# Softmax probabilities turned by a product with a diagonal of one over the row sums, instead of scaled and transposed

## The edit

In both stages VectorE computes one over the row sums and no longer scales the probabilities. Pool (after multiplying by the gates in the sparse stage) writes a 128 x 128 diagonal matrix for each head and kind of keys, the identity times the reciprocal of each row, in two alternating buffers; it waits until the unit two before has been turned. TensorE turns the unscaled exponentials by a float32 product with that diagonal in place of a transpose against the identity. In the hybrid stage Pool's splits of the later weight units are placed between the diagonals.

```diff
--- before.py
+++ after.py
@@ -1210,6 +1210,8 @@
         self.next = len(K.W.units)
 
         self.st = [(K.small[:, 64 * u:64 * u + 4], K.small[:, 64 * u + 16:64 * u + 20]) for u in range(4)]
+        self.rc = K.sig("recip", 8)
+        self.dg = K.yT.rearrange("p k t -> p (k t)")[:, 0:1024].rearrange("p (b i t) -> p b i t", b=2, i=4)
         self.mx3, self.den3 = [K.small[:, at:at + 16].rearrange("p (m h) -> p m h", m=2) for at in (320, 336)]
 
     def bank(self, j):
@@ -1336,7 +1338,7 @@
             for x in range(2):
                 for c in range(m + 1):
                     at = (x * (m + 1) + c) * P
-                    t = pe.tr(b[:, at:at + P], self.S[:, h, x, c * P:(c + 1) * P], K.ident)
+                    t = pe.mm(b[:, at:at + P], self.S[:, h, x, c * P:(c + 1) * P], self.dg[:, w % 2, 2 * r + x, :])
         t.then_inc(self.tr.h, 1)
 
     def values(self, pe, w):
@@ -1474,7 +1476,7 @@
                 self.keep(dve, (12, 15).index(j))
         for i in range(14):
             if 1 < i < 10:
-                self.probs(dve, i - 2)
+                self.inverse(dve, i - 2)
             if i > 5:
                 w = i - 6
                 dve.wait_ge(*self.oh(w))
@@ -1575,22 +1577,21 @@
         dve.turn()
         dve.redneg(m22, self.S[:, 2 * u:2 * u + 2, :, 0:nk], ALU.max).then_inc(self.mx.h, 1)
 
-    def probs(self, dve, w):
-        m, u = w // 4, w % 4
-        nk = P * (m + 1)
+    def inverse(self, dve, w):
+        _, den = self.st[w % 4]
+        dve.wait_ge(*self.ex(w))
+        dve.e.reciprocal(den, den).then_inc(self.rc.h, 1)
+
+    def probs(self, pool, w):
+        K, m, u = self.K, w // 4, w % 4
         _, den = self.st[u]
         d22 = den.rearrange("p (h x) -> p h x", h=2)
-        dve.wait_ge(*self.ex(w))
-        dve.mark(dve.e.reciprocal(den, den))
-        dve.turn()
-        dve.mark(dve.tt(d22, d22, self.gate[:, m, 2 * u:2 * u + 2, 1:3], ALU.mult))
-        dve.turn()
-        for r in range(2):
-            h = 2 * u + r
-            for x in range(2):
-                s = self.S[:, h, x, 0:nk]
-                t = dve.ts(s, s, den[:, 2 * r + x:2 * r + x + 1], None, ALU.mult)
-        t.then_inc(self.pr.h, 1)
+        pool.wait_ge(*self.rc(w))
+        pool.mark(pool.tt(d22, d22, self.gate[:, m, 2 * u:2 * u + 2, 1:3], ALU.mult))
+        pool.turn()
+        if w > 1:
+            pool.wait_ge(*self.tr(w - 2))
+        pool.tt(self.dg[:, w % 2], bc_mid(K.ident, 4), bc(den, P), ALU.mult).then_inc(self.pr.h, 1)
 
 
 
@@ -1606,6 +1607,8 @@
             if j == 2:
                 pool.wait_ge(*self.gt(0))
                 self.pw[1].load(pool)
+        for w in range(8):
+            self.probs(pool, w)
         self.down.pool(pool)
         self.exit.pool(pool)
         W.lo_pool(pool, self.next + 5)
@@ -2364,6 +2367,8 @@
         n = 16
         self.s1, self.mx, self.ex, self.pr, self.tr, self.pta, self.pv, self.oh, self.ol = [
             K.sig(x, n) for x in ("scores", "rowmax", "exps", "probs", "turned", "pta", "pv", "oh", "ol")]
+        self.rc = K.sig("recip", 16)
+        self.dg = K.yT.rearrange("p k t -> p (k t)")[:, 0:512].rearrange("p (b r t) -> p b r t", b=2, r=2)
         self.ga, self.gs = sg("hy_gatt", 8), sg("hy_gsig", 1)
         self.datt = Down(K, T1, "w_proj_att_2", self.oT, 8, lambda k: self.ol(8 + k))
         self.mm, self.ma, self.mh, self.ml = [sg("hy_" + x, 8) for x in ("mm", "ma", "mh", "ml")]
@@ -2630,7 +2635,7 @@
         for r in range(2):
             for c in range(m + 1):
                 at = (r * (m + 1) + c) * P
-                t = pe.tr(K.ps[4 + w % 2][:, at:at + P], self.S[:, w % 4, r, c * P:(c + 1) * P], K.ident)
+                t = pe.mm(K.ps[4 + w % 2][:, at:at + P], self.S[:, w % 4, r, c * P:(c + 1) * P], self.dg[:, w % 2, r, :])
         t.then_inc(self.tr.h, 1)
 
     def values(self, pe, w):
@@ -3046,16 +3051,18 @@
         dve.turn()
         dve.redneg(mx, S, ALU.max).then_inc(self.mx.h, 1)
 
-    def probs(self, dve, w):
-        nk = P * (w // 8 + 1)
+    def inverse(self, dve, w):
         _, den = self.st[w % 4]
         dve.wait_ge(*self.ex(w))
-        dve.mark(dve.e.reciprocal(den, den))
-        dve.turn()
-        for r in range(2):
-            s = self.S[:, w % 4, r, 0:nk]
-            t = dve.ts(s, s, den[:, r:r + 1], None, ALU.mult)
-        t.then_inc(self.pr.h, 1)
+        dve.e.reciprocal(den, den).then_inc(self.rc.h, 1)
+
+    def probs(self, pool, w):
+        K = self.K
+        _, den = self.st[w % 4]
+        pool.wait_ge(*self.rc(w))
+        if w > 1:
+            pool.wait_ge(*self.tr(w - 2))
+        pool.tt(self.dg[:, w % 2], bc_mid(K.ident, 2), bc(den, P), ALU.mult).then_inc(self.pr.h, 1)
 
 
 
@@ -3081,9 +3088,11 @@
         self.dssd.pool(pool)
         for j in range(8):
             W.lo_pool(pool, self.u2 + j + 6)
-        W.lo_pool(pool, self.u3 + 5)
-        for j in range(8):
-            W.lo_pool(pool, self.u3 + j + 6)
+        W.lo_pool(pool, self.u3 + self.EARLY + 5)
+        for w in range(16):
+            self.probs(pool, w)
+            if w in self.LATE:
+                W.lo_pool(pool, self.u3 + self.EARLY + self.LATE.index(w) + 6)
         self.datt.pool(pool)
         W.lo_pool(pool, self.down.u + 5)
         self.down.pool(pool)
```

## The program it belongs to

```python
def masked_softmax(s, mask):
    ...
    return p / jnp.maximum(jnp.sum(p, -1, keepdims=True), 1e-30)

def nsa_attention(q, gates, kc, vc, k_slc, v_slc, k_win, v_win):
    ...
        p = masked_softmax(s.reshape(B, G, R, Q_BLOCK, -1), mask.reshape(B, G, R, Q_BLOCK, -1))
        o_slc = jnp.einsum("bgrtm,bgtmd->btgrd", p.astype(vs.dtype), ...
    ...
        p = masked_softmax(s, mask)
        o_win = jnp.einsum("bgrts,bsgd->btgrd", p.astype(vwb.dtype), vwb)
        return gb[..., 0:1] * o_cmp + gb[..., 1:2] * o_slc + gb[..., 2:3] * o_win

def dsa_branch(q, c_kv, q_idx, k_idx, w_idx, kv_norm_w, w_uk, w_uv):
    ...
        p = jax.nn.softmax(s, axis=-1).astype(sel.dtype)
```

## Baseline

| what | before |
|---|---|
| median of 3 runs (lowest, highest) | 3259.66 us (3236.47, 3263.28) |
| profiled execution: time, span | 3230.96 us, 3228.8 us |
| granted TensorE clock, mean | 0.979 |
| TensorE busy | 3092.2 us, 96% |
| VectorE busy | 1808.6 us, 56% |
| ScalarE busy | 1524.9 us, 47% |
| Pool busy | 902.4 us, 28% |
| chain that ended last | TensorE 81%, VectorE 11%, ScalarE 4% |

### Profiler output for the unedited kernel

One profiled execution on the slowest core, in us unless ns is written; L12 is line 12 of the kernel. 1 busy time (PEld: TensorE's weight loads), 2 busy tenths in 40 slices (PEclk: granted clock), 3 DMA queues, 4 the chain that ended last, 5 costly groups with the idle time before them and its releaser, 6 DMA issues.

```text
span 3228.8 us, 63976 instructions
## 1 busy us (share of the span) xinstructions
PE 3092.2 (96%) x27302; PEld 2965.1 (92%) x27302; DVE 1808.6 (56%) x3058; ACT 1524.9 (47%) x2581; POOL 902.4 (28%) x478
## 2 busy tenths in 40 slices
PE   8999999999899999998999999999999999998999
PEld 8998899998688999998898989989988999997898
DVE  5556555547765645446567644454455547547554
ACT  5444454543422544436656545444444445444453
POOL 3321132331333332322221313322222322322232
PEclk9999999999899999999999999999999999999999
DMA  7552355554201555644342436535432554551353
GB/s 241 195 173 85 118 193 173 194 193 162 99 3 35 174 193 176 196 162 138 113 163 95 155 111 203 196 127 180 159 123 87 190 178 144 187 178 65 118 192 135
DMA packets 133387, 484.54 MB, mean 150 GB/s; under 512 B 14959, under 2 KB 17151, under 8 KB 132399
## 3 DMA queue, kind: packets, MB, share of 16 engines
q1 hardware_dynamic: 131120, 470.25, 43.5%
q0 software_dynamic: 1984, 10.19, 1.0%
HBM read 479.34 MB, written 1.05 MB: 149 GB/s over the span
## 4 chain that ended last, share of the span: by engine, by line
PE 81%; DVE 11%; ACT 4%; issue 2%; POOL 1%; DMA 0%; SPq 0%; DVEq 0%; ACTq 0%; POOLq 0%
PE ps L185 80%; DVE lo L162 2%; ACT hi L182 1%; DVE sq L162 1%; ACT arena L182 1%; DVE tmp L170 1%; PE ps L193 1%; DVE yT L170 1%; DVE arena L170 1%; DVE arena L162 1%; ACT L182 1%; POOL small L162 1%; DVE hl L170 0%; DVE xT L162 0%; POOL lo L162 0%
## 5 line engine op out<-in xcount | busy, mean ns | idle before, releaser
L162 POOL TENSOR_TENSOR lo<-raw,hi 128x1024 fp32r<-128x1024 f32 x271 | 689.6, 2545 | 1675.4 <-ACT hi L182 1675.4
L182 ACT ACTIVATE hi<-raw 128x1024 fp32r<-128x1024 f32 x814 | 852.9, 1052 | 420.7 <-PE ps L185 310.8
L185 PE MATMUL ps<-hh,lo 128*128 128x256 f32 x3696 | 1020.8, 279 | 0.0
L185 PE MATMUL ps<-hh,hi 128*128 128x256 f32 x3456 | 963.3, 282 | 24.8 <-ACT arena L182 8.9
L162 DVE TENSOR_TENSOR lo<-raw,hi 128x1024 fp32r<-128x1024 f32 x543 | 705.2, 1303 | 476.4 <-ACT hi L182 459.3
L185 PE MATMUL ps<-hl,hi 128*128 128x256 f32 x3456 | 929.1, 279 | 0.4 <-DVE hl L162 0.4
L185 PEld LDWEIGHTS ps<-hh,lo 128*128 128x128 f32 x3696 | 701.1, 190 | 0.0
L185 PEld LDWEIGHTS ps<-hh,hi 128*128 128x128 f32 x3456 | 656.5, 190 | 33.6 <-ACT arena L182 12.3
L185 PEld LDWEIGHTS ps<-hl,hi 128*128 128x128 f32 x3456 | 641.1, 190 | 0.7 <-DVE hl L162 0.6
L185 PE MATMUL ps<-hfh,lo 128*128 128x256 f32 (+1 forms) x1760 | 491.1, 279 | 0.0
L185 PE MATMUL ps<-hfh,hi 128*128 128x256 f32 (+1 forms) x1520 | 424.2, 279 | 0.0
(11 more groups left out here) (390 smaller groups left out, 4709.6 us busy)
## 6 DMA issues: line engine op xcount, KB each, us to landing
raw<-in_l_ffn_w_gate SPq DMA_DIRECT2D x88, 512.0 KB, 3.7
raw<-in_l_ffn_w_up SPq DMA_DIRECT2D x88, 512.0 KB, 4.2
raw<-in_l_ffn_w_down SPq DMA_DIRECT2D x88, 512.0 KB, 3.3
raw<-in_g SPq DMA_DIRECT2D x88, 512.0 KB, 3.4
raw<-in_u SPq DMA_DIRECT2D x88, 512.0 KB, 3.3
raw<-in_d SPq DMA_DIRECT2D x88, 512.0 KB, 3.4
raw<-in_ffn_w_gate SPq DMA_DIRECT2D x44, 512.0 KB, 4.2
raw<-in_ffn_w_up SPq DMA_DIRECT2D x44, 512.0 KB, 4.3
```

Source lines behind the costliest of these rows:

```text
L162: return self.e.tensor_tensor(o, a, b, op)
L182: return self.e.activation(o, a, f, **kw)
L185: return self.e.matmul(o, a, b, start=first, stop=final, skip_group_check=loose)
```

## On the chip

About level: a run takes 0.39% more time than it did.

| | before | after |
|---|---|---|
| median of 20 runs each | 3247.72 us (3232.29 to 3263.28) | 3260.73 us (3243.43 to 3274.93) |
| profiled execution: time, span | 3230.96, 3228.8 us | 3243.43, 3241.5 us |
| granted TensorE clock, mean | 0.979 | 0.98 |

The ratio is 1.0039, with a 95% interval of 1.0024 to 1.0055: the kernel became slower by 12.7 us (7.8 to 17.9); the two medians are 13.0 us apart.

The account below looks back on a forecast made before the run. Where the change acts, TensorE and VectorE were taken to share the limit. Products add 12 us; hybrid idle time, the sparse start and the clock give back 2 each, leaving +6 us: 3265 us, range 3240 to 3280.

Parts of the forecast that it names:

- The added products cost 12 us of TensorE: Both attention stages: 96 blocks at 0.126 us more as full products than as transposes, 12 us on TensorE.
- About 2 us come back in the hybrid stage: Hybrid stage: TensorE's idle time waiting for VectorE would be given back, about 2 us.
- About 2 us come back at the start of the sparse stage: Start of the sparse stage: about 2 us would be given back.
- Perhaps 2 us of clock come back: Tail, where the granted clock falls to 0.50: denser products may keep it up, giving back perhaps 2 us.
- Pool's diagonals are hidden but for the first unit: Both stages: a diagonal per unit, at most 1277 ns on idle Pool, lengthens only the first unit, by under 1 us.
- VectorE loses near 17 us: Sparse and hybrid stages: VectorE's scaling, 351 ns for 256 columns, is taken away, near 17 us of VectorE.
- The total: Whole kernel: 12 us added less three times 2 given back leaves +6 us, or 0.2%, for 3265 us.
- The strongest way to the other side: Both stages: VectorE's path truly limits and the clock stays full in both tails; about 3254 us; no separate chance given.

## Afterwards

### Why the prediction was right, and where its terms were off

The forecast was 3265 us in a range of 3240 to 3280, within 1% as by far the likeliest; measured were 3260.73 us and 12.7 us slower than before (7.8 to 17.9).

**The main cause is TensorE's work: a float32 product takes 0.235 us a block of 128 x 128 where a transpose takes 0.121.** For 96 blocks that is 10.9 us. At a nearly equal granted clock (0.93 and 0.94) the sparse attention's stretch went from 51.7 and 51.9 us to 57.1 and 57.1, and the hybrid one from 47.9 (three profiles, 47.81 to 47.96) to 51.6 (three, 51.46 to 51.72): 5.3 + 3.7 = 9.0 us, or 0.28%, which the interval of the timing holds. With that product alone, VectorE still scaling and no diagonals, the stretches were 56.8 and 51.7 us, the same; with everything but the product they were 53.7 (at a clock of 0.87) and 46.3 us, the latter 1.6 us below before. The forecast of the time was helped by luck, as the point on the total shows.

Point by point:

- *The added products cost 12 us of TensorE.* The mechanism held; the size was 10.9, since 0.256 and 0.13 us were taken from whole rows divided by eight, and the pitch, the time from one block to the next, is 0.235 and 0.121.
- *About 2 us come back in the hybrid stage, where TensorE idled for VectorE.* Right: 48 blocks at 0.114 us are 5.5 us and 3.7 arrived, 1.8 came back. The sum is that of five waits of TensorE for VectorE's scaled probabilities in the kernel before, 1.82 us, which are gone with the longer products:

```profile
1727.40 0.71 PE L185 MATMUL ps<-cst 128*128 128x128 f32 x4 [0.38 <-DVE arena L166]
...
1729.71 0.71 PE L185 MATMUL ps<-cst 128*128 128x128 f32 x4 [0.16 <-DVE arena L166]
...
1732.02 0.71 PE L185 MATMUL ps<-cst 128*128 128x128 f32 x4 [0.16 <-DVE arena L166]
...
1738.94 0.71 PE L185 MATMUL ps<-cst 128*128 128x128 f32 x4 [0.56 <-DVE arena L166]
...
1741.24 0.71 PE L185 MATMUL ps<-cst 128*128 128x128 f32 x4 [0.56 <-DVE arena L166]
```

  With the products alone and VectorE still scaling the stretch was as long (51.7 us), so it was not VectorE's relief that gave this back.
- *About 2 us come back at the start of the sparse stage.* Wrong: 5.3 of 5.5 us arrived. Between the first turns and the tail of that stage TensorE idled only 0.29 and 0.16 us in the kernel before, so there was nothing to give back. Its second profile, the first row being the one ahead of the first turns:

```profile
298.28 1.22 PE L185 MATMUL ps<-cst 128*128 128x128 f32 x4 [0.79 <-DVE arena L166]
...
304.55 0.68 PE L185 MATMUL ps<-cst 128*128 128x128 f32 x4 [0.29 <-ACT arena L182]
...
308.78 0.68 PE L185 MATMUL ps<-cst 128*128 128x128 f32 x4 [0.16 <-ACT arena L182]
```

  VectorE did finish sooner, and then waited for TensorE's scores. Timeline of VectorE, kernel after:

```profile
301.59 0.18 DVE L1583 RECIPROCAL small<-small 128x4 f32<-128x4 f32 x1 [0.17 <-ACT arena L182]
304.31 1.28 DVE L170 SCALAR_TENSOR_TENSOR arena<-cst,ps 128x512 f32<-128x512 f32 x2 [2.54 <-PE ps L185]
```

- *Perhaps 2 us of clock come back, as denser products may keep it up.* Not shown, and not excluded. The tail of the sparse stage still has its low spell: at 328.32 us of the kernel after, eight products took 3.11 us instead of 1.95, at a clock of 0.66 over 328 to 332 us. The mean granted clock of the whole stretch was 0.85, 0.93, 0.93 and 0.87 in the four traces that transpose there (the last is everything but the product), and 0.94, 0.91, 0.94 and 0.94 in the four with products (the full change twice, the sparse stage alone, the product alone). That leans the way of the forecast, but four traces a side are too few, and at a nearly equal clock a gain of this kind is left out. Averaged as they came, the sparse stretches are 53.0 us (three of the unchanged stage) and 57.2 (four with products), 4.1 us apart instead of 5.3. The Trainium skill, TensorE: Matmul & The Clock Gate, Part 4: PE-mode transpose, says that a transpose doesn't count as busy for the clock in the same way as a product, from which one could expect the gain. The traces here agree in direction and do not settle it.
- *Pool's diagonals are hidden but for the first unit.* Right: 1041 and 615 ns each. TensorE waited 1.08 us for the first diagonal, where it waited 0.79 us for the scaled probabilities in both profiles of before. In the whole trace of after it waits for no other diagonal, and its waits for the weight parts that Pool splits add up to 4.7 us both before and after. The Trainium skill, GPSIMD Engine Reference, 1. Specifications, says that Pool shares its interfaces to SBUF with VectorE, in contention where a VectorE instruction has two inputs in SBUF or runs in a two-port mode. This case hardly tests it: VectorE's low part of the result (two inputs in SBUF) took 0.28 us before and after, but in the steady part of the hybrid stage it does not run beside a diagonal (1744.08 to 1744.36 us, the diagonal from 1744.51). VectorE's bias (one input in SBUF, one in PSUM) did run beside one at 1738.31 us and took 0.73 us, against 0.75 before.
- *VectorE loses near 17 us.* Right, 17.2 us, though the forecast counted the scalings of the two stages wrongly: each has 16 of 256 columns and 16 of 128, so its 32 and 32 are those of both together.
- *The total.* Some 6 us were added to a median of 3 runs, 3259.66, to give 3265, where 20 runs have 3247.72. That the forecast time is 4 us from the measured one is luck: the base was 12 us too high and the effect nearly 8 us too small (5.3 us from 3259.66 to 3265, 13.0 between the medians). Of the effect, the two terms given back that did not come are up to 4 us. The interval reaches from 7.8 us up and the stretches show 9.0; what the timing has above that was not traced to any instruction.
- *The strongest way to the other side* had VectorE's path as the true limit, and 8 us off it. With the product left out VectorE's relief was worth about 2 us, so the 8 were never there to be gained. VectorE and TensorE were level (3.93 and 4.00 us of 4 at 308 to 312 us of the kernel before), and relieving one of two level engines while loading the other only costs. In the steady part of the hybrid stage a unit of the second query block takes 2.76 us after (1743.12 to 1745.88) and 2.30 before (1732.57 to 1734.87), 0.46 us more for four blocks:

```profile
1743.12 1.06 PE L185 MATMUL ps<-yT,arena 128*128 128x128 f32 x8
1744.10 1.30 PE L185 MATMUL ps<-arena 128*64 128x128 f32 x12
1745.33 0.71 PE L185 MATMUL ps<-cst 128*128 128x128 f32 x4
1745.88 1.06 PE L185 MATMUL ps<-yT,arena 128*128 128x128 f32 x8
```

```profile
1732.57 0.60 PE L193 MATMUL ps<-cst,arena 128*128 128x128 f32 x4
1733.09 1.30 PE L185 MATMUL ps<-arena 128*64 128x128 f32 x12
1734.32 0.71 PE L185 MATMUL ps<-cst 128*128 128x128 f32 x4
1734.87 0.60 PE L193 MATMUL ps<-cst,arena 128*128 128x128 f32 x4
```

The first four rows are the kernel after, the last four the kernel before. They name everything that fills the unit, and only the turn has grown.

### What to carry to other kernels

To fold a scaling into a transpose is free only where the product costs what the transpose costs. In float32 it took twice as long here, so it can pay only where TensorE has slack in that very stretch. Where two engines are level, price what the other one gains against what this one gives: here moving 17 us off VectorE was worth about 2 us with the transposes kept and nothing beside the products, and putting 11 us on TensorE cost 9. For an effect of 0.3% in a kernel whose runs spread over 1%, compare the lengths of the changed stretches over several traces, with the granted clock of each beside it, before believing one pair.

### What the runs showed of the hardware

- The same code in the sparse stretch took 51.7, 51.9 and 55.5 us, with a mean granted clock of 0.93, 0.93 and 0.85. In one pair of traces this hid 3.7 of the 5.3 us that the change costs there at a nearly equal clock.
- A float32 product of 128 x 128 by 128 leaves two records and has a pitch of 0.235 us at a clock of 1.00 (2.4 GHz), a transpose of the same block one record and 0.121 us (kernels after and before, sparse stage).
- Pool's product of 512 columns with a broadcast factor took 1.04 us in the sparse stage (1041 ns), where a product of two full operands of that size took 1.28 us elsewhere in the kernel.
